# Tiles 1, 2 and 3 as one group behind the mixers, the sample by itself, and its expert rows last

## The chip, the cores and the metric

One core of a Trainium2 chip runs the whole kernel. The metric is the device time of one execution in microseconds (us), the median of three runs. The engines are TensorE (PE in the profile; its weight loads are PEld), VectorE (DVE), ScalarE (ACT), GpSimd (POOL) and SyncE (SP). All five run their own instruction streams and meet at semaphores. Matrix work is done in fp32.

## What is computed

One layer of a decoder for a prompt of 512 tokens and a sample of 8 tokens (one step of eight sequences), with a model width of 1024. The layer has three parts, each with an RMSNorm ahead and a plain residual add behind it, and a last norm follows:

```
h += W_out [ retention heads | sparse-attention heads ](RMSNorm(h))
h += memory attention (4 heads over 256 memory tokens)(RMSNorm(h)) @ w_mo
h += PEER experts (8 heads, 16 of 16384 experts a head)(RMSNorm(h))
y  = RMSNorm(h)
```

The third part sets the time:

```
q = (xc @ wq).reshape(PEER_CHUNK, PEER_HEADS, 2, PEER_DKEY // 2)
s = jnp.einsum('chpd,hpkd->chpk', q, subkeys).astype(jnp.float32)
...
expert = jnp.take_along_axis(cidx, sel, axis=-1)
g = jax.nn.softmax(top, axis=-1)
act = jax.nn.gelu(jnp.einsum('cd,chkd->chk', xc, u[expert]).astype(jnp.float32))
return jnp.einsum('chk,chkd->cd', (g * act).astype(v.dtype), v[expert])
```

Each token needs 128 experts (8 heads of 16), and an expert is a row of u and one of v, 8 KB together. For 520 tokens that is 545 MB of rows which are gathered from device memory. The memory keys and values of the prompt are computed; those of the sample lie in caches of its eight sequences (cache_mem_k, cache_mem_v).

## The kernel before

**Tiles.** Tokens are handled in tiles of 128: tiles 0 to 3 are the prompt, and tile 4 (SAMPLE) holds the sample's 8 rows. The mixers of the prompt come first and fill the first 530 us. What comes behind the mixers (output projection W_out, memory attention, expert queries, key scores, choice of experts) is done in groups of tiles that share one load of the weights: front is tile 0, ahead of the experts; mid is tiles 1 and 2; back is tile 3 and, for the output projection and the memory queries, the sample; tail is the sample alone, for the memory output and the expert queries.

**Pairs.** The expert phase is one hand-written loop over 260 pairs (PAIRS). 256 of them are prompt pairs: pair (n, x) is two of the 16 experts of head n % 8 for the tile n // 8, so a tile takes 64 pairs and its first ones are 0, 64, 128 and 192 if none of the sample's lies ahead. Four are the sample's: each covers two groups of 128 expert rows. Before, these four stand ahead of the last head of tile 3. For each pair POOL issues two indirect gathers (L883), 128 rows of 8 KB each, into a ring of 7 buffers (RING); a buffer is free for the next gather once TensorE has read it (row_free). VectorE makes the dot products with u (L2544, one instruction a gather), ScalarE the gelu, VectorE the coefficients (L2580), and TensorE multiplies them with the rows of v and sums them in PSUM (L1548, 32 instructions a pair for the prompt; L1528 for the sample). At the end of a tile VectorE adds the sums to h (add_sum, 11 instructions); the final norm of a tile and its store follow.

**Steps.** The other stages ride along in that loop. Each engine has a generator background() that yields the number of the pair at which its next piece is due, and advance() runs what is due behind the pair's own instructions. Behind the rows of pair p, TensorE then does the pieces of step p, and only then waits for the coefficients of the next pair:

```
        def advance(steps, last):
            while upcoming.setdefault(steps, 0) <= last:
                upcoming[steps] = next(steps)
```

A group's steps are: output_steps (cat transposes, pieces of W_out: L1149, then row transposes and memory queries), unit_steps (memory attention: a unit is a head of a tile; scores L1172, transposes, values L1181), row_steps (memory output, L1201, and the norm's transposes), expert_steps (expert queries, one head a step, L1214, and key scores, L1228). Between mid and back stand the mixers of the sample (SAMPLE_AT, PAGES_AT, KEYS_AT, VALUES_AT, STATE_AT), and between back and tail the sample's memory attention on the caches (MEM_KEYS_AT, MEM_VALUES_AT).

**Weights.** They go through two halves of a bank, 2 MiB each, filled by SP with load_half (L745) in an order written out by hand (LOADS); each load waits until TensorE has read what the half held. A group's loads are w_out in two halves, w_mq, w_mo, and wq in two halves. SP also stores y (L835) and makes the sample's round trips through memory; it does all in one order.

## Time and profile before

| what | value |
|---|---|
| median of 3 runs | 2049.16 us (2046.89 to 2050.1) |
| profiled execution, its own time | 2048.12 us |
| span of it, first to last instruction | 2046.3 us |
| granted TensorE clock, mean | 0.725 of full speed |
| PE busy, matmul | 1369.4 us, 67% of the span |
| PEld busy, weight loads (beside PE) | 622.2 us, 30% |
| DVE busy | 1296.1 us, 63% |
| ACT busy | 413.4 us, 20% |
| POOL busy | 657.9 us, 32% |
| moved by DMA | 661.02 MB, mean 323 GB/s |

The profiled execution is 1.0 us under the median. The busy shares are means over the mixers (to about 530 us), where TensorE is the busiest, and the expert phase behind them, where most of the bytes move; what a change in one stage is worth has to be read from that stage. The granted clock is the share of full speed that TensorE was given: 1.0 is 2.4 GHz, 0.5 is 1.2 GHz.

### The profile page before, as it was taken

What the parts mean: (1) busy time and instruction counts of PE and PEld (TensorE: products, weight loads), DVE (VectorE), ACT (ScalarE), POOL (GpSimd) and SP (SyncE); (2) the same over time, 40 slices, a digit from 0 to 9 for tenths busy, and PEclk for the clock granted to TensorE, in tenths of its full rate; (3) what the DMA queues carried; (4) which work ended last, traced back from release to release, by engine and by line L of the source; (5) the groups of instructions that cost most, each with busy time, mean ns of one, the idle gap of its engine ahead of it and who ended that gap; (6) DMA issues with size and microseconds to landing.
All of it is one profiled execution on the core that took longest, in us unless ns stands there. A gap on an engine that the chain in (4) does not pass through costs nothing. (4 is left out here: it accounts for less than half of the span.)

```text
span 2046.3 us, 32633 instructions
## 1 busy us (share of the span) xinstructions
PE 1369.4 (67%) x12543; PEld 622.2 (30%) x12543; DVE 1296.1 (63%) x4087; ACT 413.4 (20%) x1262; POOL 657.9 (32%) x560
## 2 busy tenths in 40 slices
PE   7999898887955775357556442755565648577652
PEld 3444765545522242012121110222242214241100
DVE  2301146731677877686776688777767676679756
ACT  3011254632121221012101101021211100211101
POOL 0000000000234444746543344334444433344441
PEclk9999878999976877568656655766687855655565
DMA  8221540064699999989999998999999989999996
GB/s 252 82 82 59 149 156 1 14 216 174 249 416 413 400 415 403 405 363 412 416 409 409 366 401 323 404 415 414 414 412 411 407 349 415 414 406 416 409 402 249
DMA packets 132466, 661.02 MB, mean 323 GB/s; under 512 B 24840, under 2 KB 32296, under 8 KB 65008
## 3 DMA queue, kind: packets, MB, share of 16 engines
q0 software_dynamic: 78016, 562.07, 67.7%
q1 hardware_dynamic: 54200, 96.74, 13.8%
q8 instruction: 100, 1.64, 0.3%
q14 instruction: 54, 0.44, 0.1%
q10 hardware_dynamic: 96, 0.13, 0.0%
HBM read 652.75 MB, written 10.33 MB: 324 GB/s over the span
## 5 line engine op out<-in xcount | busy, mean ns | idle before, releaser
L883 POOL DMA_INDIRECT arena<-in_peer_uv,expert x512 | 610.9, 1193 | 1093.1 <-PE row_sum L1548 711.4
L2544 DVE CUSTOM_DVE_ANT_0 arena<-arena 128x1024 f32<-128x1024 f32 x520 | 637.8, 1227 | 371.5 <-DMA arena<-in_peer_uv,expert 362.8
L1548 PE MATMUL row_sum<-arena 32*32 32x512 f32 x8192 | 446.3, 909 | 591.0 <-DVE arena L2580 561.0
L1548 PEld LDWEIGHTS row_sum<-arena 32*32 32x32 f32 x8192 | 70.3, 125 | 802.1 <-DVE arena L2580 766.7
L1761 ACT ACTIVATE arena<-arena 128x2 f32<-128x2 f32 x260 | 53.3, 205 | 1110.6 <-DVE arena L2544 1110.5
L937 PE MATMUL bank<-arena 128*128 128x512 f32 (+2 forms) x288 | 101.1, 578 | 0.0
L937 PE MATMUL row_sum<-arena 128*128 128x512 f32 (+3 forms) x272 | 96.8, 559 | 0.0
L1214 PEld LDWEIGHTS bank<-arena 128*128 128x128 f32 x448 | 81.4, 254 | 34.7 <-issue 30.8
L1214 PE MATMUL bank<-arena 128*128 128x128 f32 (+2 forms) x448 | 90.4, 358 | 1.5 <-ACT arena L1604 0.8
L1149 PE MATMUL bank<-arena 128*128 128x512 f32 (+1 forms) x160 | 76.6, 628 | 0.7 <-issue 0.7
L1764 ACT ACTIVATE arena<-arena 128x2 f32<-128x2 f32 x260 | 53.3, 205 | 106.2 <-DVE arena L2550 106.1
L858 POOL DMA_INDIRECT arena<-in_cache_cmp_k,blk_idx x2 | 2.0, 1002 | 198.6 <-PE bank L937 198.6
L2563 DVE TENSOR_TENSOR arena<-arena 128x64 f32<-128x64 f32 x256 | 57.6, 225 | 7.3 <-DVE arena L2553 0.2
L937 PEld LDWEIGHTS bank<-arena 128*128 128x128 f32 (+1 forms) x288 | 44.0, 169 | 54.6 <-issue 53.1
L937 PEld LDWEIGHTS row_sum<-arena 128*128 128x128 f32 (+1 forms) x272 | 43.0, 171 | 51.8 <-issue 50.1
L2580 DVE SCALAR_TENSOR_TENSOR arena<-arena 128x64 f32<-128x64 f32 x256 | 56.6, 221 | 0.1
L2550 DVE SCALAR_TENSOR_TENSOR arena<-arena 128x2 f32<-128x2 f32 x260 | 40.6, 156 | 9.1 <-ACT arena L1761 6.0
L1995 DVE TENSOR_TENSOR arena<-arena 128x256 f32<-128x256 f32 (+5 forms) x20 | 6.4, 320 | 61.3 <-ACT arena L1625 61.1
L2544 DVE DVE_READ_ACCUMULATOR2_ANT arena<- 128x1 f32 x520 | 42.6, 82 | 0.0
L1149 PEld LDWEIGHTS bank<-arena 128*128 128x128 f32 (+1 forms) x160 | 27.6, 180 | 48.3 <-issue 48.3
L1666 ACT ACTIVATE arena<-arena 128x128 f32<-128x128 f32 (+3 forms) x64 | 35.4, 555 | 33.4 <-DVE arena L2095 33.3
L2553 DVE TENSOR_TENSOR arena<-arena 128x2 f32<-128x2 f32 x260 | 40.2, 154 | 0.0
(322 smaller groups left out, 1962.2 us busy)
## 6 DMA issues: line engine op xcount, KB each, us to landing
arena<-in_peer_wq SPq DMA_DIRECT2D x8, 2048.0 KB, 28.8
arena<-in_w_in SPq DMA_DIRECT2D x6, 2048.0 KB, 7.9
arena<-in_w_mo SPq DMA_DIRECT2D x4, 2048.0 KB, 19.6
arena<-in_w_out SPq DMA_DIRECT2D x4, 2048.0 KB, 16.1
arena<-in_peer_uv,expert POOLq DMA_INDIRECT x512, 10.4
arena<-in_w_mq SPq DMA_DIRECT2D x3, 2048.0 KB, 29.0
arena<-in_w_out SPq DMA_DIRECT2D x8, 512.0 KB, 14.1
arena<-in_cache_mem_k SPq DMA_DIRECT2D x2, 2048.0 KB, 19.9
```

Of the source, the lines that this page charges most:

```text
L883: pool.indirect_dma_start(out=ring[k], out_offset=None, in_=a["peer_uv"], in_offset=bass.IndirectOffsetOnAxis(ap=idx, axis=0)).then_inc(ro ...
L937: ins = pe.matmul(bank[at:at + R, 0:w], hnT[:, k, t * P:t * P + R], w_last[:, k, :] if last else w_buf[:, i % 2, k, 0:w], start=(k < step) ...
L1149: ins = pe.matmul(banks[b][0:R, :], grp.catT[t][:, k, 0:R], grp.w_out(k, half), start=(k == 0), stop=(k == KC - 1))
L1214: ins = pe.matmul(bank[:, 0:cols.stop - cols.start], grp.wq(k, hh), grp.hnT[:, k, cols], start=(k == 0), stop=(k == KC - 1))
L1548: ins = pe.matmul(row_sum[y][o * QUARTER:(o + 1) * QUARTER, cols], spread[tokens, p % SPREADS, y, :], ring[k][tokens, D + half * 512:D + ( ...
L1761: act.activation(gelu_w[:, c0:c0 + 2], act_p[:, c0:c0 + 2], ACT.Square, scale=GELU_A ** 0.5).then_inc(act_squared, 1)
L1764: act.activation(gelu_w[:, c0:c0 + 2], gelu_w[:, c0:c0 + 2], ACT.Tanh, scale=GELU_B).then_inc(gelu_tanh, 1)
L2544: return dve.tensor_tensor_reduce(out=ring[k][:, 0:D], in0=ring[k][:, 0:D], in1=other, scale=1.0, scalar=0.0, op0=ALU.mult, op1=ALU.add, a ...
L2550: stt(out=gelu_w[:, cols], in0=gelu_w[:, cols], scalar=1.0, in1=act_p[:, cols], op0=ALU.add, op1=ALU.mult).then_inc(gelu_in, 1)
L2553: gate_mark(tt(gated_x[:, cols], act_p[:, cols], half_gate[:, cols], ALU.mult))
L2563: gate_mark(tt(gated_spread[:, p % 2], ident4.unsqueeze(1).broadcast_to((P, 2, QUARTER)), gated_x[:, pair_cols(n, x)].unsqueeze(2).broadca ...
L2580: ins = stt(out=spread[:, p % SPREADS], in0=gelu_w[:, cols].unsqueeze(2).broadcast_to((P, 2, QUARTER)), scalar=1.0, in1=gated_spread[:, p ...
```

## The change

The groups are cut otherwise. mid is now tiles 1, 2 and 3; back is the sample alone, with all its stages, and tail is gone with its loads of w_mo and of both halves of wq. SP loads the memory cache ahead of back's w_mo and wq. mid's stages get their own spacing: 12 output pieces in 8 steps, its units four in three steps (unit_at), merged with the memory outputs of each tile (MID_ROWS) as soon as its units are done, and expert queries of 384 columns, one head a step as before. All stages of the sample get other step numbers. The four pairs of the sample come behind the last head of tile 3; add_sum of tile 3 then runs in the sample's second pair, ScalarE squares tile 3 in the third, loads Sqrt's table ahead of the end, and the sample's sum and final norm are the last work of the kernel.

```diff
-SAMPLE_PAIRS_AT = HEADS - 1
-
-
-def expert_pairs():
-
-    order = []
-    for n in range(HEADS):
-        if n == SAMPLE_PAIRS_AT:
-            order += [(HEADS, x) for x in range(DB // 2)]
-        order += [(n, x) for x in range(TOPK // 2)]
-    return order
-
-
-PAIRS = expert_pairs()
+PAIRS = [(n, x) for n in range(HEADS) for x in range(TOPK // 2)] + [(HEADS, x) for x in range(DB // 2)]
...
-SAMPLE_AT = 46
-PAGES_AT = 51
-KEYS_AT, VALUES_AT, KIND_DONE = (61, 97), (83, 110), (93, 116)
-STATE_AT = 117
-BACK_OUT = 131
-MEM_KEYS_AT = 173
+MID_UNITS = 18
+MID_ROWS = {1: 24, 2: 28, 3: 31}
+MID_QUERIES = 37
+SAMPLE_AT = 50
+PAGES_AT = 53
+KEYS_AT, VALUES_AT, KIND_DONE = (65, 101), (87, 114), (97, 120)
+STATE_AT = 121
+BACK_OUT = 135
+MEM_KEYS_AT = BACK_OUT + 15
 MEM_VALUES_AT = MEM_KEYS_AT + 22
 SAMPLE_ROWS = MEM_VALUES_AT + 10
-HNS_AT = SAMPLE_ROWS + 18
+SAMPLE_QUERIES = SAMPLE_ROWS + 7
+HNS_AT = SAMPLE_QUERIES + 12
 NORM_COLS = 11
 STEPS_DONE = 999
...
-                return 2 * self.tiles[0] + 2 * half + self.tiles.index(t)
+                return 2 * self.tiles[0] + len(self.tiles) * half + self.tiles.index(t)
...
         front = Group(1, (0,), 4)
-        mid = Group(2, (1, 2), 2, (0, 1))
-        back = Group(3, (3, SAMPLE), 2, (1, 0))
-        tail = Group(4, (3, SAMPLE), 2, (0, 1))
+        mid = Group(2, (1, 2, 3), 2, (0, 1))
+        back = Group(3, (SAMPLE,), 2, (1, 0))
...
-        LOADS = [["mid out", "mid mq", "mid wq", "back out", "back mo", "back wq", "keys", "values", "last wq"],
-                 ["front mo", "mid out", "mid mo", "mid wq", "back out", "back mq", "back wq", "keys", "values",
-                  "last mo", "last wq"]]
+        LOADS = [["mid out", "mid mq", "mid wq", "back out", "keys", "values", "back mo", "back wq"],
+                 ["front mo", "mid out", "mid mo", "mid wq", "back out", "back mq", "keys", "values", "back wq"]]
 
...
-        tail.mo_in = load_in(tail.home[1], "last mo")
-        tail.wq_in = [load_in(r, "last wq") for r in tail.home]
...
+        def merged(*chains):
+
+            at = [next(chain) for chain in chains]
+            while min(at) < STEPS_DONE:
+                k = at.index(min(at))
+                yield at[k]
+                at[k] = next(chains[k], STEPS_DONE)
+
+        def unit_at(at, i):
+            return at + 3 * i // 4
+
+        def out_parts(grp, at):
+            order = [(t, half, part) for half in range(2) for t in grp.tiles for part in range(2)]
+            return [(at + (2 * i // 3 if grp is mid else i), *what) for i, what in enumerate(order)]
+
+        def scores_at(grp, at):
+            return [(at + H + 1 + i + (four if i == 2 else 0), t, four) for i, t in enumerate(grp.tiles) for four in range(2)]
...
-            sp.wait_ge(out_done, 4)
+            sp.wait_ge(out_done, 2 + 3)
             load_half(mid.home[0], w_mq)
-            sp.wait_ge(out_done, 6)
+            sp.wait_ge(out_done, 2 + 6)
             load_half(mid.home[1], w_mo_rows)
             sp.wait_ge(qm_done, 2 * HM)
             load_half(mid.home[0], wq[:, :, halves[0]])
-            sp.wait_ge(mo_done, 6)
+            sp.wait_ge(mo_done, 2 + 6)
...
-            sp.wait_ge(out_done, 2 * PT)
+            sp.wait_ge(out_done, 2 * PT + 1)
             load_half(back.home[0], w_mq)
-            sp.wait_ge(out_done, 2 * NT)
-            load_half(back.home[1], w_mo_rows)
-            sp.wait_ge(qm_done, 3 * HM)
-            load_half(back.home[0], wq[:, :, halves[0]])
-            sp.wait_ge(mo_done, 2 * PT)
-            load_half(back.home[1], wq[:, :, halves[1]])
-
-            for piece, (s, v) in enumerate(((qp_done, 2 * H + 4), (qp_done, 3 * H), (m_keyT_done, DB),
-                                            (m_keyT_done, 2 * DB))):
+
+            for piece, (s, v) in enumerate(((out_done, 2 * NT), (qm_done, 3 * HM), (m_keyT_done, DB), (m_keyT_done, 2 * DB))):
                 name, b0 = ("cache_mem_k", "cache_mem_v")[piece // 2], 4 * (piece % 2)
                 sp.wait_ge(s, v)
-                sp.dma_start(bank_rows[1 - piece % 2],
+                sp.dma_start(bank_rows[piece % 2],
                              a[name][0].rearrange("b (p m) h d -> p b (m h d)", m=2)[:, b0:b0 + 4, :]
-                             ).then_inc(bank_in[1 - piece % 2], 16)
+                             ).then_inc(bank_in[piece % 2], 16)
             sp.wait_ge(m_oT_done, PT * HM + 1)
-            load_half(tail.home[1], w_mo_rows)
+            load_half(back.home[1], w_mo_rows)
             sp.wait_ge(m_oT_done, PT * HM + 2)
-            load_half(tail.home[0], wq[:, :, halves[0]])
+            load_half(back.home[0], wq[:, :, halves[0]])
             sp.wait_ge(mo_done, 2 * NT)
-            load_half(tail.home[1], wq[:, :, halves[1]])
-            for i, t in enumerate((0, 1, 2, SAMPLE, 3)):
+            load_half(back.home[1], wq[:, :, halves[1]])
+            for t in range(NT):
                 R = rows_of(t)
-                if t == SAMPLE:
+                if t == PT - 1:
                     sp.wait_ge(gates_ready, 1)
                     for dst, src in ((sc_expert, expert_p[0:64, :]), (sc_gate, best_v[0:64, 0:TOPK])):
                         sp.dma_start(dst.rearrange("b (h k) -> (b h) k", h=H), src).then_inc(scratch_stored, 16)
                     sp.wait_ge(scratch_stored, 80)
                     sp.dma_start(expert_s[:, :], sc_expert.rearrange("b s -> s b"), allow_slow_non_contiguous=True).then_inc(idx_ready, 16)
                     sp.dma_start(half_gate[:, SLOTS:SLOTS + DB], sc_gate.rearrange("b s -> s b"), allow_slow_non_contiguous=True).then_inc(hns_in, 16)
-                sp.wait_ge(y_ready, i + 1)
+                sp.wait_ge(y_ready, t + 1)
                 dst = out["y_prompt"][0, t * P:(t + 1) * P, :] if t < PT else out["y_sample"][:, 0, :]
...
             def output_steps(grp, at):
-                order = [(t, half, part) for half in range(2) for t in grp.tiles for part in range(2)]
-                for i, (t, half, part) in enumerate(order):
-                    yield max(at + i, 0)
-                    if grp is back and i == 1:
-                        cat_transposes(SAMPLE)
+                for when, t, half, part in out_parts(grp, at):
+                    yield max(when, 0)
                     output_piece(grp, t, half, part)
+                done = at + (8 if grp is mid else 7)
                 for i, t in enumerate(grp.tiles):
-                    yield at + 9 + 2 * i
+                    yield done + 2 * i
                     transpose_rows(grp.hn[t][0:rows_of(t)], rows_of(t))
                 for hh in range(HM):
...
-                    yield at + i
+                    yield unit_at(at, i)
...
-            def row_steps(grp, at, tiles):
-                for i, t in enumerate(tiles):
-                    for half in range(2):
-                        yield at + 2 * i + half
-                        if half == 0:
-                            pe.wait_ge(m_oT_ready, HM * min(t + 1, PT) + (t == SAMPLE))
-                        memory_output(grp, t, half)
-                for i, t in enumerate(tiles[:-1]):
-                    yield at + 2 * i + 5
-                    transpose_rows(grp.hn[t], P)
-                yield at + 2 * len(tiles) + 3
-                transpose_rows(grp.hn[tiles[-1]][0:rows_of(tiles[-1])], rows_of(tiles[-1]))
-
-            def expert_steps(grp, at, tiles):
-                cols = slice(grp.at[tiles[0]], grp.at[tiles[-1]] + rows_of(tiles[-1]))
+            def row_steps(grp, t, at):
+                for half in range(2):
+                    yield at + half
+                    if half == 0:
+                        pe.wait_ge(m_oT_ready, HM * min(t + 1, PT) + (t == SAMPLE))
+                    memory_output(grp, t, half)
+                yield at + 5
+                transpose_rows(grp.hn[t][0:rows_of(t)], rows_of(t))
+
+            def expert_steps(grp, at):
                 for hh in range(H):
                     yield at + hh
-                    expert_query(grp, hh, cols)
-                for i, t in enumerate(tiles):
-                    yield at + H + 1 + i
+                    expert_query(grp, hh, slice(0, grp.width))
+                for when, t, four in scores_at(grp, at):
+                    yield when
                     pe.wait_ge(qp_ready, grp.nth * H)
-                    for four in range(2):
-                        key_scores_of(grp, t, four)
+                    key_scores_of(grp, t, four)
 
             def background():
 
-                yield from output_steps(mid, -2)
-                yield from unit_steps(mid, 15, mid.tiles)
-                yield from row_steps(mid, 27, mid.tiles)
-                yield from expert_steps(mid, 35, mid.tiles)
+                yield from output_steps(mid, 0)
+                yield from merged(unit_steps(mid, MID_UNITS, mid.tiles), *[row_steps(mid, t, at) for t, at in MID_ROWS.items()])
+                yield from expert_steps(mid, MID_QUERIES)
...
-                yield from row_steps(tail, SAMPLE_ROWS, (SAMPLE,))
-                yield from expert_steps(tail, SAMPLE_ROWS + 6, (SAMPLE,))
+                yield from row_steps(back, SAMPLE, SAMPLE_ROWS)
+                yield from expert_steps(back, SAMPLE_QUERIES)
...
-                if (n, x) == (HEADS - 1, 5):
-                    mean_square(h[0:DB, SAMPLE, :], hn3[:, SAMPLE, :], x_done, 1, True)
-            mean_square(h[:, PT - 1, :], hn3[:, 3, :], sum_added, 4 * PT, True)
+                if (n, x) == (HEADS, 2):
+                    mean_square(h[:, PT - 1, :], hn3[:, 3, :], sum_added, 4 * PT, True)
+            act.activation(rstd[:, 0:1], eps_col, ACT.Sqrt)
+            mean_square(h[0:DB, SAMPLE, :], hn3[:, SAMPLE, :], x_done, 1, True)
...
-                if n % H == 0 and 0 < n < HEADS and x == 1:
+                if n % H == 0 and n and x == 1:
...
-                if (n, x) == (HEADS - 1, 4):
-                    sample_sum()
-                if (n, x) == (HEADS - 1, 6):
-                    final_norm(SAMPLE)
             pair_spread(p, *previous)
             pair_coefs(p, *previous)
-            add_sum(PT - 1)
             final_norm(PT - 1)
+            sample_sum()
+            final_norm(SAMPLE)
 
 
```

ScalarE's and VectorE's steps are rewritten in the same way to go with TensorE's, and some buffers (key scores, hnT, catT, hn) lie elsewhere.

## Rows read from the trace of the kernel before

**Rows 1.** Part 2 of the page: forty slices of 51 us, TensorE's clock and bandwidth

```profile
PEclk9999878999976877568656655766687855655565
GB/s 252 82 82 59 149 156 1 14 216 174 249 416 413 400 415 403 405 363 412 416 409 409 366 401 323 404 415 414 414 412 411 407 349 415 414 406 416 409 402 249
```

**Rows 2.** VectorE's dots in 756.9:796.9, 1696.3:1785.1 and 1785.2:1843.1 (busy, mean ns | idle)

```profile
L2544 DVE CUSTOM_DVE_ANT_0 arena<-arena 128x1024 f32<-128x1024 f32 x16 | 19.6, 1227 | 9.3 <-DMA arena<-in_peer_uv,expert 9.2
...
L2544 DVE CUSTOM_DVE_ANT_0 arena<-arena 128x1024 f32<-128x1024 f32 x28 | 34.4, 1229 | 31.0 <-DMA arena<-in_peer_uv,expert 31.0
...
L2544 DVE CUSTOM_DVE_ANT_0 arena<-arena 128x1024 f32<-128x1024 f32 x22 | 27.0, 1226 | 13.6 <-DMA arena<-in_peer_uv,expert 13.6
```

**Rows 3.** Windows: stretch, length, busy PE, PEld, DVE, ACT, POOL, clock, DMA, GB/s

```profile
695.70:741.40 45.70, 32.04 (x307) 11.86 (x306) 35.67 (x113) 13.22 (x32) 19.02 (x17) 0.76 1.01 399
741.40:787.80 46.40, 40.42 (x425) 26.53 (x425) 35.02 (x117) 6.07 (x28) 22.87 (x19) 0.98 1.01 417
883.00:922.00 39.00, 22.93 (x276) 8.62 (x292) 34.41 (x99) 8.01 (x24) 19.07 (x16) 0.75 0.86 346
1310.00:1696.20 386.20, 234.61 (x2642) 99.36 (x2640) 279.58 (x905) 68.14 (x234) 153.23 (x132) 0.71 0.99 404
1696.20:1785.00 88.80, 57.23 (x591) 28.40 (x575) 57.24 (x189) 14.00 (x43) 34.64 (x29) 0.58 1.02 414
1785.00:1843.00 58.00, 46.86 (x492) 28.07 (x493) 43.82 (x144) 7.56 (x38) 25.35 (x22) 0.56 1.01 407
2012.10:2046.30 34.20, 8.09 (x128) 1.16 (x128) 21.11 (x45) 8.26 (x17) 3.15 (x3) 0.50 0.40 165
```

**Rows 4.** Timeline of TensorE, mid's expert queries (start us, us, instruction)

```profile
740.24 4.53 PE L1214 MATMUL bank<-arena 128*128 128x256 f32 x16
...
745.79 3.72 PE L1214 MATMUL bank<-arena 128*128 128x256 f32 x16
...
750.61 3.72 PE L1214 MATMUL bank<-arena 128*128 128x256 f32 x16
```

**Rows 5.** Timeline of SP, the last loads of weights and the stores behind them

```profile
1699.91 0.37 SPq L745 DMA_DIRECT2D arena<-in_w_mo  x1
1725.05 22.22 SPq L745 DMA_DIRECT2D arena<-in_peer_wq  x2
1747.32 4.29 SPq L835 DMA_DIRECT2D out_y_prompt<-arena  x2
```

**Rows 6.** Timeline of TensorE, rows of two pairs at the sample's expert queries

```profile
1793.77 2.02 PE L1548 MATMUL row_sum<-arena 32*32 32x512 f32 x32 [0.52 <-DVE arena L2580]
...
1799.23 2.01 PE L1548 MATMUL row_sum<-arena 32*32 32x512 f32 x32
```

**Rows 7.** Timeline of TensorE, mid's memory outputs

```profile
694.73 5.08 PE L1201 MATMUL bank<-arena 128*128 128x512 f32 x8
...
700.81 3.70 PE L1201 MATMUL bank<-arena 128*128 128x512 f32 x8
704.44 1.14 PE L1548 MATMUL row_sum<-arena 32*32 32x512 f32 x32
```

**Rows 8.** Timeline of the end: a dot, a sample sum, add_sum, the table load

```profile
2010.84 1.23 DVE L2544 CUSTOM_DVE_ANT_0 arena<-arena 128x1024 f32<-128x1024 f32 x1 [1.07 <-DMA arena<-in_peer_uv,expert]
...
2012.49 0.67 DVE L2608 TENSOR_TENSOR arena<-arena,bank 8x512 f32<-8x512 f32 x1
...
2031.05 7.73 DVE L2600 TENSOR_TENSOR arena<-arena,row_sum 128x512 f32<-128x512 f32 x11 [2.35 <-PE row_sum L1548]
...
2039.98 1.28 ACT L1593 ACT_TABLE_LOAD   x1
```

**Rows 9.** Timeline of TensorE, the sample's expert rows

```profile
1974.28 8.64 PE L1528 MATMUL bank<-arena 128*8 128x512 f32 x16 [3.15 <-DVE arena L2574]
1984.26 3.60 PE L1528 MATMUL bank<-arena 128*8 128x512 f32 x8 [1.34 <-DVE arena L2574]
```

**Rows 10.** Timeline of VectorE, the first dot

```profile
536.63 1.23 DVE L2544 CUSTOM_DVE_ANT_0 arena<-arena 128x1024 f32<-128x1024 f32 x1 [5.85 <-DMA arena<-in_peer_uv,expert]
```

More of the change, by code:

```diff
@@ L441, in trunk_kernel @@
         back.oT_m = ar.take(HM, back.width)
-        back.m_probs = ar.take(3, NMEM)
-        back.m_probsT = ar.take(2, NMEM)
-        back.hn = {t: hn3[:, t, :] for t in back.tiles}
-        tail.hnT, tail.qT_p, tail.oT_m, tail.hn = back.hnT, back.qT_p, back.oT_m, back.hn
+        back.hn = {SAMPLE: cat[:, SAMPLE, :]}
         ar = base.part(AREA2, AREA2W)
@@ L2245, in output_steps @@
             def output_steps(grp, at):
-                for i in range(4):
-                    half, y = divmod(i, 2)
-                    t = grp.tiles[y]
-                    yield at + 2 * i + 2
-                    residual(grp, out_done, out_added, t, half, grp.out_index(t, half))
-                    if i == 3:
-                        tile_norm(grp, grp.tiles[0], MEM)
-                yield at + 10
-                tile_norm(grp, grp.tiles[1], MEM)
+                pieces = [(t, half) for half in range(2) for t in grp.tiles]
+                adds_at, norms_at = ((1, 3, 4, 5, 7, 8), (7, 9, 11)) if grp is mid else ((2, 4), (6,))
+                todo = sorted([(when, 0, i) for i, when in enumerate(adds_at)] + [(when, 1, i) for i, when in enumerate(norms_at)])
+                for when, which, i in todo:
+                    yield at + when
+                    if which:
+                        tile_norm(grp, grp.tiles[i], MEM)
+                    else:
+                        t, half = pieces[i]
+                        residual(grp, out_done, out_added, t, half, grp.out_index(t, half))
             def unit_steps(grp, at, tiles):
@@ L2264, in unit_steps, with row_steps @@
                         mem_max(grp, units[i - 1])
[L2266 to L2274 removed]
+            def row_steps(grp, t, at):
+                for half in range(2):
+                    yield at + 1 + half
+                    residual(grp, mo_done, mo_added, t, half, 2 * t + half)
+                yield at + 4
+                tile_norm(grp, t, FFN)
             def background():
[L2278 to L2280 removed]
+                yield from output_steps(mid, 0)
+                yield from merged(unit_steps(mid, MID_UNITS, mid.tiles), *[row_steps(mid, t, at) for t, at in MID_ROWS.items()])
                 yield SAMPLE_AT + 4
@@ L2396, in background @@
                 mem_norm(back, PT * HM, ms_probs[0:32, :])
-                yield from row_steps(tail, SAMPLE_ROWS, (SAMPLE,))
+                yield from row_steps(back, SAMPLE, SAMPLE_ROWS)
                 yield STEPS_DONE
```

123 lines of the change are left out of this document (47 added, 76 removed).

## The prediction

> **What bounds the kernel now.** I read the page's forty slices first, then the windows by stage, then the lines of VectorE in two stretches, then the timelines of TensorE and SP, and the end of the timeline last. From slice 12 on the slices show 400 to 418 GB/s, with a few dips, while TensorE's granted clock goes up and down between 0.5 and 0.9 [rows 1]. So behind the first gathers (about 531 us) the kernel is bound by bytes. A pair of expert rows is two gathers of 1 MB; where nothing else is loaded, VectorE's dots stand 2.5 us apart, 16 in 40 us [rows 2], so a pair takes 5.0 us. The figure is a floor: no stretch with more work on the engines is quicker. Everything else that is loaded, and each time that the gathers aren't issued soon enough, comes on top of 260 x 5.0 us.
>
> The reader is to see three such extras in the windows [rows 3]. One is loads: 1696.2 to 1785.0 is at full rate (414 GB/s) and holds 14 pairs [rows 2] in 88.8 us, 18.8 over the floor. Another is add_sum at a tile's end: 883 to 922 falls to 346 GB/s, 6.5 us of bandwidth gone. The third is the end, 34.2 us behind the dots of pair 256.
>
> TensorE isn't the bound in the stretch of mid's expert queries, but near it. At 2.4 GHz, the rows of a pair and one query head (16 instructions of 256 columns) repeat in 750.61 - 745.79 = 4.82 us [rows 4], and the stretch is at 0.98 of the clock and 417 GB/s [rows 3]. This is 0.2 us under the floor. Whoever makes that step wider makes TensorE the bound there; that is the point on which this change turns.
>
> **Part one: three loads less.** The group tail goes, and with it w_mo once and both halves of wq, 3 x 2 MiB. They are issued at 1699.9, 1725.1 and 1746.9 [rows 5]. The 18.8 us over the floor of that stretch hold them and two 0.5 MiB stores of y (the third of that merged row goes out later); the stores are 1.05 MB at 414 GB/s, 2.5 us. The loads thus cost 16.3 us. By bytes alone, 6.29 MB at 414 GB/s, it is 15.2; if the stores had cost nothing, 18.8. I take **-16.3** (15.2 to 18.8). The other loads stay, four each for mid and back plus four of the memory cache. SP's order changes (the keys come ahead of back's w_mo and wq); each has its bank free some six or more steps ahead of its use, and I give that nothing. If the second half of back's w_out, which stands on SP behind the sample's cat round trip (now seven steps ahead of its use, before nine), is late, TensorE's rows stand behind it, and some 3 us are lost.
>
> **Part two: tile 3 goes into mid.** Its instructions are the same in number on ScalarE and VectorE, and on TensorE fewer: queries are 384 wide in place of 256 and, in back, 136 or 128. In back they were hidden: from 1310 to 1696 (66 pairs, loads among them) TensorE was busy in 235 of 386 us [rows 3]. In mid the same 50 or so pairs now carry 12 output pieces for 8, 12 units for 8, 6 memory outputs for 4, and wider queries. TensorE does a pair's rows, then what the step holds, then the next rows; late rows free the ring late, and POOL's gathers stand behind that. How much lateness is free: with the sample's queries at 1.2 GHz TensorE repeats in 1799.23 - 1793.77 = 5.46 us [rows 6] for eight pairs, 0.46 over, 3.7 in all; the stretch of 11 pairs [rows 2] took 58.0 us [rows 3], 3.0 over the floor, of which a store took 1.3. So 1.7 came through and **2.0** were absorbed. I take 2 us off each burst.
>
> - Output pieces. One is eight instructions of 512 columns, as a memory output is: 704.44 - 700.81 = 3.63 us [rows 7], and rows are 1.1; 1.5 a pair make 6.5. Steps 1 to 3 are 1.5 over each, 4.5 less 2: 2.5 us. From step 3 w_mq's load stretches pairs to about the same 6.5, and it covers the rest.
> - Memory queries, steps 14 to 17. 128 columns more: 16 instructions of 512 columns would take 7.3 us, 16 of 256 take 3.72 [rows 4, 7]; midway is 5.5, 1.8 more, and the pair 6.55. Four times 1.55 is 6.2, less 2; the load of wq issued behind the fourth covers that one: 2.6 us.
> - Units and memory outputs, steps 18 to 33. A memory output is 3.63 us, the first 5.08 as the clock was low [rows 7]. A unit is two instructions of 256 columns and six of 128, by the 0.23 us of 256 columns 1.2 us [rows 4]. At step 24 two units and an output meet: 2.4 + 3.6 + 1.1 = 7.1, and the second unit waits for ScalarE's exp in the same step; at step 25 the output waits for the copy that frees its bank. By the order of waits the rows are up to 5 us late, again some 3.5 at step 29: less 2 each, with other steps making up, 3.5 us.
> - Expert queries, steps 37 to 44: 1.55 over eight times. The second load of wq, issued at step 32, stretches pairs until about 38, so two are covered: 9.3 less 2, 7.3 us.
>
> Sum **+16** (bounds: 5, if ring and loads absorb twice what I took; 24, if nothing is absorbed). What mid loses today is replaced by this: 695.7 to 741.4 is at 399 GB/s, 2.0 us under 417: **-2**. VectorE has 75 to 78% in these stretches [rows 3]; a third more units adds some 0.3 us a pair, which fits under TensorE's lateness. The third tile's cat transposes and copies stand ahead of the first rows, in the wait for the first gather.
>
> **Part three: the sample alone.** Its queries at 8 columns cost 3.5 us a head, today and afterwards [rows 6]. They move from steps 211 to 218 to 189 to 196, where add_sum of tile 2 stops VectorE at 193 for 7.7 us; their lateness of 1.7 us goes under that stop: **-1.3**. The state section moves four steps and then touches add_sum of tile 1 at pair 129, beside w_out's load; I leave it at 0 (-3 to +3). The gathers of pages move by two to four pairs on POOL, unchanged in number.
>
> **Part four: the end.** Today the last pair's rows, add_sum (7.73 us), Square, a table load (1.28), the norm and the store follow the last dots [rows 8], to 34.2 us from the dots of pair 256 [rows 3, 8]. Afterwards, from the same dots (T): add_sum of tile 3 from T+0.6 to T+8.3, a dot and the coefficients to T+10. The sample's eight rows took 8.64 + 2 x 3.60 = 15.8 us of TensorE [rows 9], to T+26. The last gather is issued once the first of them is free, T+13.6, and lands about 6 us later (the first one of all: 5.85 of waiting [rows 10]), so it isn't last. Behind add_sum today come 2046.3 - 2038.8 = 7.5 us; without the table load and with two sums of 0.67 for the sample [rows 8] it is 7.5 again: T+33.7. **-0.5** (-1.5 to +12, if all eight rows run at 1.2 GHz, 3.5 us each).
>
> **Sum.** -16.3 + 16 - 2 - 1.3 - 0.5 = -4.1. The profiled execution took 2048.12 us, 1.0 under the median; 2044.0 for it, **2045.0** on the scale of the median.
>
> **The rivals.**
> 1. The bursts are hidden. The ring holds 3.5 pairs, and before the trace shows TensorE near-full at 36 to 44 without loss. With bursts at 5 in place of 16: 2034. Against: the 8-column queries came through with 1.7 of 3.7.
> 2. Slower: bursts begin at 1.2 GHz. They follow light steps, in which the clock fell; the first query head of today took 4.53 for 3.72, the first memory output 5.08 for 3.70 [rows 4, 7]. If a first head runs at 1.2 GHz throughout, it is 5.5 us longer; two such make +11: about 2056. It decides once it exceeds 4 + 4 us, that is one and a half heads. For it: 0.76 of the clock from 695.7 to 741.4 [rows 3]. Against: in today's bursts the clock rose within the first head. The Trainium skill, TensorE: Matmul & The Clock Gate (the HAM clock gate), has the throttled state as the default, which activity releases; that is this rival's rule, and today's first heads agree with it by only 0.8 and 1.4 us.
> 3. The end: sample rows at 1.2 GHz, half of the way +8: about 2053. For: TensorE is idle for the 10 us before them; against: before, the clock rose behind the first row.
> 4. The three loads can't stay by accident: SP issues them no more. That they were hidden is excluded by 414 GB/s.
>
> **How the numbers follow.** Forecast, bursts of 12 to 21: 0.45, 2041 to 2050. Rival 1: 0.20. Rival 2: 0.18. Rival 3: 0.11. A late w_out or another new wait: 0.06, about 2050 to 2056. A measurement of this kernel tells about 0.2%, 4.1 us. Faster than 2045.1: half the forecast (0.24) and rival 1: 0.44. Within: 0.21 of the forecast and 0.10 of the rest: 0.31. Slower than 2053.3: most of rival 2 and parts of the last two: 0.25. The range leaves out the deep ends of rivals 1 and 2: 2034 to 2057; the forecast's own is 2041 to 2050.
>
> **What would show it.** SP with three loads fewer behind the memory cache; pairs of 5.0 us there. In mid, dots 6.4 to 6.6 us apart for the pairs about three behind the steps 39 to 44, TensorE without a wait in them, and DMA rates under 380 GB/s; if these stay at 415, the bursts are hidden. Query heads of 10 us would be rival 2. At the end, eight sample rows of 1.75 us behind the first, or of 3.5. What would make it wrong most likely: the 2 us, and waits between engines within one step.

## The result and the profile after

| | before | with the change |
|---|---|---|
| median of the runs on one chip | 2049.63 us (2046.89 to 2051.49, 4 runs) | 2061.73 us (2058.65 to 2065.07, 4 runs) |
| ratio to before, 95% interval | | 1.0072 (1.0048 to 1.0095) |
| profiled execution, span | 2046.3 us | 2056.8 us |
| second dot of pair 0 ends at | 541.4 us | 539.0 us |
| second dot of pair 255 ends at | 2007.1 us | 2018.5 us |

The change makes the kernel 12 us slower, where 4 us faster was forecast, and the time lies above the range, which ended at 2057. Of the 10.5 us between the spans, -2.4 lie ahead of the first dot (in the mixers and tile 0's stages, whose work is the same; over the runs below that dot ends anywhere from 535.9 to 544.2), +13.8 between the dots of pairs 0 and 255, and -0.9 behind them. So the question is what became of the loads that were saved.

One measure answers it for every stretch: the bandwidth lost, which is its length times (1 - rate / 416 GB/s), as the prediction read it in [rows 3]. The stretches are cut at the ends of the second dots of the same pairs in both kernels. First the windows of the kernel before, for pairs 0 to 7 (mid's output pieces), 15 to 19 (memory queries), 23 to 31 (units and memory outputs) and 35 to 47 (expert queries and key scores):

```profile
541.40:583.60 42.20, 29.77 (x273) 10.26 (x272) 37.91 (x131) 6.96 (x21) 13.53 (x13) 0.89 1.02 413
628.30:654.10 25.80, 12.24 (x141) 4.00 (x141) 17.77 (x68) 3.62 (x15) 9.87 (x9) 0.57 1.02 411
674.10:716.20 42.10, 30.95 (x305) 11.69 (x304) 33.66 (x114) 8.26 (x31) 17.58 (x17) 0.84 1.00 400
741.40:803.30 61.90, 49.14 (x575) 31.39 (x573) 46.44 (x151) 11.61 (x44) 30.01 (x25) 0.94 1.01 411
```

The same pairs with the change, and the end, from the second dot of pair 256:

```profile
539.00:582.80 43.80, 40.48 (x263) 15.29 (x264) 36.56 (x129) 5.68 (x20) 14.45 (x12) 0.92 0.95 371
630.10:655.80 25.70, 24.09 (x217) 11.19 (x215) 16.27 (x60) 4.17 (x14) 8.88 (x9) 1.00 0.93 349
681.10:726.50 45.40, 37.11 (x358) 17.75 (x357) 38.86 (x131) 16.00 (x54) 19.44 (x17) 0.92 0.92 354
750.00:828.60 78.60, 66.19 (x584) 33.28 (x584) 47.88 (x155) 13.47 (x43) 32.00 (x26) 0.87 0.88 337
...
2023.40:2056.80 33.40, 15.52 (x32) 2.88 (x32) 20.67 (x47) 8.47 (x18) 3.15 (x3) 0.76 0.41 162
```

The reader is to see the last column fall and TensorE's busy time (the number behind the length) come near the length of the stretch: 40.5 of 43.8 us, 24.1 of 25.7. In the other two TensorE also waits (37.1 of 45.4, 66.2 of 78.6). In lost bandwidth:

| stretch | before | with the change | more | forecast |
|---|---|---|---|---|
| pairs 0 to 7, output pieces | 0.3 | 4.7 | 4.4 | 2.5 |
| 15 to 19, memory queries | 0.3 | 4.1 | 3.8 | 2.6 |
| 23 to 31, units and memory outputs | 1.6 | 6.8 | 5.2 | 3.5 - 2 |
| 35 to 47, expert queries | 0.7 | 14.9 | 14.2 | 7.3 |
| sum | 2.9 | 30.5 | 27.6 | 13.9 |

So mid gave away 27.6 us more, twice what was forecast, and that alone turns the sign. From pair 55 to pair 255 the two kernels lose nearly the same, about 45 and 46 us. One trace is not exact: with the change and in the runs below that leave a stretch's code alone, it loses 2.5 to 4.7 us (pairs 0 to 7), 4.1 to 5.4 (15 to 19), 6.4 to 7.2 and once 9.7 (23 to 31), and 14.8 to 15.8 (35 to 47). The dots of pairs 40 to 47 (VectorE, the lines of 773.2 to 828.7) wait for rows for 23.5 us in all and stand 3.5 us apart, where [rows 2] had 2.5:

```profile
L2511 DVE CUSTOM_DVE_ANT_0 arena<-arena 128x1024 f32<-128x1024 f32 x16 | 19.6, 1227 | 23.5 <-DMA arena<-in_peer_uv,expert 23.5
```

The wait is named as one for DMA, but the gathers are late because the ring is not free: TensorE's timeline has no gap from the first head on. The part shown begins with the rows of pair 36 and ends with those of 44 and 45:

```profile
760.03 2.02 PE L1532 MATMUL row_sum<-arena 32*32 32x512 f32 x32 [2.60 <-DVE arena L2547]
765.26 7.73 PE L1210 MATMUL bank<-arena 128*128 128x384 f32 x16 [3.20 <-ACT arena L1588]
772.92 1.14 PE L1532 MATMUL row_sum<-arena 32*32 32x512 f32 x32
773.99 5.44 PE L1210 MATMUL bank<-arena 128*128 128x384 f32 x16
779.36 1.14 PE L1532 MATMUL row_sum<-arena 32*32 32x512 f32 x32
780.43 5.44 PE L1210 MATMUL bank<-arena 128*128 128x384 f32 x16
...
812.63 5.44 PE L1210 MATMUL bank<-arena 128*128 128x384 f32 x16
818.01 2.37 PE L1532 MATMUL row_sum<-arena 32*32 32x512 f32 x64
```

Three things are to be seen, against [rows 4]: a step now repeats in 6.44 us (780.43 - 773.99); the first head took 7.73 us, not 5.44, as the clock was low (granted 0.70 over the head, 1.00 in the next); and TensorE stood 3.20 us ahead of it for ScalarE. (The pieces of step p stand ahead of the rows of pair p, behind those of pair p - 1, and not behind the rows of pair p as it was put in the section on the kernel.)

SP's timeline behind the memory cache has one w_mo and two halves of wq and no load after them, against [rows 5]; the page has 654.72 MB moved in place of 661.02:

```profile
1585.84 0.37 SPq L748 DMA_DIRECT2D arena<-in_w_mo  x1
1609.79 23.72 SPq L748 DMA_DIRECT2D arena<-in_peer_wq  x2
1633.56 3.75 SPq L831 DMA_DIRECT2D out_y_prompt<-arena  x2
```

And the end, answering to [rows 8, 9] (timeline; T, the end of the dots of pair 256, is 2023.5):

```profile
2023.93 7.72 DVE L2567 TENSOR_TENSOR arena<-arena,row_sum 128x512 f32<-128x512 f32 x11
...
2033.35 11.93 PE L1512 MATMUL bank<-arena 128*8 128x512 f32 x24 [10.13 <-DVE arena L2541]
...
2046.54 3.60 PE L1512 MATMUL bank<-arena 128*8 128x512 f32 x8 [1.27 <-DVE arena L2541]
...
2050.18 1.27 DVE L2575 TENSOR_TENSOR arena<-arena,bank 8x512 f32<-8x512 f32 x2 [2.39 <-PE bank L1512]
```

### The profile page after: what moved, and what is told of

Read it like the earlier page. It is cut to its first block and busy times, and to the rows that moved or that the text cites. A ratio compares the mean times of both kernels' runs of the same rounds, so it can differ in the third digit from the quotient of the medians.

```text
span 2056.8 us, 32365 instructions
## 1 busy us (share of the span) xinstructions
PE 1376.0 (67%) x12415; PEld 600.0 (29%) x12415; DVE 1297.1 (63%) x4087; ACT 415.0 (20%) x1255; POOL 659.9 (32%) x560
## 2 busy tenths in 40 slices
DMA packets 129857, 654.72 MB, mean 318 GB/s; under 512 B 24792, under 2 KB 32248, under 8 KB 62400
## 5 line engine op out<-in xcount | busy, mean ns | idle before, releaser
L1532 PE MATMUL row_sum<-arena 32*32 32x512 f32 x8192 | 459.1, 936 | 593.2 <-DVE arena L2547 562.9
L1210 PE MATMUL bank<-arena 128*128 128x8 f32 (+2 forms) x320 | 83.6, 412 | 4.7 <-ACT arena L1588 4.0
L1210 PEld LDWEIGHTS bank<-arena 128*128 128x128 f32 x320 | 61.4, 256 | 42.3 <-issue 22.3
L1159 PE MATMUL bank<-arena 128*128 128x8 f32 (+2 forms) x160 | 40.9, 404 | 1.1 <-ACT arena L1588 1.1
## 6 DMA issues: line engine op xcount, KB each, us to landing
arena<-in_w_out SPq DMA_DIRECT2D x8, 512.0 KB, 14.2
```

The source lines that it names most:

```text
L1159: ins = pe.matmul(bank[:, 0:grp.width], grp.w_mq()[:, k, hh * P:(hh + 1) * P], grp.hnT[:, k, :], start=(k == 0), stop=(k == KC - 1))
L1210: ins = pe.matmul(bank[:, 0:cols.stop - cols.start], grp.wq(k, hh), grp.hnT[:, k, cols], start=(k == 0), stop=(k == KC - 1))
L1532: ins = pe.matmul(row_sum[y][o * QUARTER:(o + 1) * QUARTER, cols], spread[tokens, p % SPREADS, y, :], ring[k][tokens, D + half * 512:D + ( ...
```

## The experiments

Four theories were in play. **A**: a burst on TensorE costs all that it holds beyond 5.0 us a pair, nothing is absorbed. **A2**, formed after the first four runs: as A, but with the burst's own waits and its cold first head in the sum, and about 2.4 us absorbed. **B**: the low clock at a burst's start is what costs. **C**: emptied rings, or new waits elsewhere, are the larger part.

### The queries of tile 3 taken out of the burst

```diff
+        LATE = (45, 45, 47, 47, 48, 48, 49, 49)
+                steps = [(at + hh, 0, hh, slice(0, 2 * P)) for hh in range(H)]
+                steps += [(LATE[hh], 2, hh, slice(2 * P, 3 * P)) for hh in range(H)]
...
-                        pool.wait_ge(qp_done, 2 * H)
+                        pool.wait_ge(qp_done, 3 * H)
```

> Tile 3's expert queries are taken out of the heads at steps 37 to 44, which are 256 columns wide again, and come 128 wide, two a step, at steps 45 to 49; the key scores of tiles 2 and 3 follow at step 50. All work is done. Theory A (a burst of TensorE costs all of its time beyond 5.0 us a pair; nothing is absorbed): eight steps of 4.82 us in place of 6.44, then about 4.8 to 5.3 a step, so 11 to 13 us come back, 2061.7 to about 2049 to 2051. Theory B (what costs is the first head at 1.2 GHz, 7.73 us for 5.44, not the width): a first head still starts cold, so less than 2 us come back. Theory C (the ring runs empty behind a burst and its refill is the larger part): some 5 us come back, as the end of the burst stays.

Measured: 2053.02 us (median of 7; before 2045.22 on that chip), ratio 1.0041 (1.0024 to 1.0057). The windows of pairs 35 to 47 and 47 to 55:

```profile
749.80:816.70 66.90, 55.21 (x595) 36.19 (x596) 47.83 (x153) 12.38 (x45) 29.64 (x25) 0.86 0.98 393
816.70:863.80 47.10, 27.46 (x411) 16.50 (x409) 32.16 (x107) 9.53 (x35) 23.55 (x23) 0.78 0.96 380
```

The first lost 3.7 us in place of 14.9, so 11.2 came back there, as A has it and B and C do not. The second lost 4.1 where the change loses 1.0: the key scores of tile 3 were one step later, SP reads the sample's rows only behind them, and TensorE stood 12.77 us for these small transfers (4.38 with the change):

```profile
765.00 5.46 PE L1227 MATMUL bank<-arena 128*128 128x256 f32 x16 [3.20 <-ACT arena L1605]
...
854.43 0.31 PE L1366 MATMUL bank<-arena 64*64 64x64 f32 x1 [12.77 <-DMA arena<-sc_gates]
```

The wait of 3.20 us and the cold first head (5.46 for 3.72) are still there, 4.9 us together, enough for the 3.7. In the time less came back than A expected: by the two ratios (1.0072 and 1.0041) 6.4 us with an interval of about 6 to either side, in place of 11 to 13; by the traces it is 11.2 less the 3.1 that the second stretch gave away.

### The same heads, narrower, at their old steps

```diff
+                wide = min(cols.stop - cols.start, 2 * P)
                 for k in range(KC):
-                    ins = pe.matmul(bank[:, 0:cols.stop - cols.start], grp.wq(k, hh), grp.hnT[:, k, cols],
+                    ins = pe.matmul(bank[:, 0:wide], grp.wq(k, hh), grp.hnT[:, k, 0:wide],
```

> Leaves out the columns of tile 3 in the expert queries on TensorE (256 columns, not 384; ScalarE still copies 384, so tile 3 works with stale values). Everything else stays at its step. Theory A: the eight steps are 4.82 us each, and the stretch of pairs 36 to 51 loses 13 to 14 us less than with the change, as before (0 to 1 us of loss left). Theory B: a first head of 5.3 us in place of 3.7 is left, and at most 2 us come back. Theory C: with no backlog there is no refill either; it can't be told from A here.

One run, 2049.0 us. Pairs 35 to 47:

```profile
755.10:822.70 67.60, 53.31 (x573) 33.84 (x575) 47.89 (x155) 12.92 (x43) 30.21 (x25) 0.83 0.98 396
```

3.3 us lost: 11.6 came back, less than the 13 to 14 that A expected, as the wait and the cold start stay. The width of the heads is the larger part.

### How much lateness is absorbed

```diff
+                for when, count in ((221, 4), (225, 6), (229, 8), (233, 10), (239, 12), (240, 12), (241, 12), (242, 12), (243, 12), (244, 12)):
+                    yield when
+                    bank = claim(0)
+                    for k in range(count):
+                        pe.matmul(bank[:, :], ident, bank_half[0][:, k % KC, :], start=True, stop=True)
```

> Adds matmuls of 512 columns that compute nothing used where only pairs run: 4, 6, 8 and 10 in steps 221, 225, 229 and 233, and 12 in each of steps 239 to 244. At 1.2 GHz (0.86 us each) the single ones hold TensorE 3.4, 5.2, 6.9 and 8.6 us, against 2.96 us in which it waits for VectorE in such a pair, so the next rows are 0.5, 2.2, 3.9 and 5.6 us late. Theory A (nothing is absorbed, as the dots run 5.0 us apart and the ring just suffices): the dots lose these 0.5, 2.2, 3.9 and 5.6 us, within 0.5. The forecast's step (2 us of each burst are absorbed): 0, 0.2, 1.9 and 3.6. The run of six repeats in about 6.3 us at 2.4 GHz once the clock is up: A says 1.3 us each for five, and some 7 for the first at 1.2 GHz, 13 to 14 in all; the forecast's step 2 less.

One run, 2104.29 us. Each of these matmuls runs as two instructions, so the holds were longer than planned, and the clock rose within them. TensorE's timeline has their true lengths:

```profile
1844.88 4.80 PE L1506 MATMUL bank<-arena 128*128 128x512 f32 x8
...
1865.25 6.58 PE L1506 MATMUL bank<-arena 128*128 128x512 f32 x12
...
1886.27 8.03 PE L1506 MATMUL bank<-arena 128*128 128x512 f32 x16
...
1908.29 10.67 PE L1506 MATMUL bank<-arena 128*128 128x512 f32 x20
...
1944.09 11.56 PE L1506 MATMUL bank<-arena 128*128 128x512 f32 x24
```

Less the 2.96 us in which TensorE waits anyway, the four single holds are 1.8, 3.6, 5.1 and 7.7 us too long. Pairs 221 to 224 took 20.3 us with the hold and 20.3 without, 225 to 228 21.0 and 21.0, 229 to 233 27.8 and 25.6, 234 to 238 30.1 and 25.2: losses of 0, 0, 2.2 and 4.9 us. So a hold that makes the rows up to 3.6 us late costs nothing, and of a longer one some 3 us are absorbed. A falls; the forecast's "2 us off each burst" was near. The run of six held 11.56 us and then repeated in 11.59 a step (rows included), so that the rows behind it started 41.5 us late; pairs 240 to 249 took 88.4 us in place of 51.3, 37.1 more: 4.4 absorbed. It is one allowance for a run, not one for each step.

### The clock at the start of the burst

```diff
+                if grp is mid:
+                    for when, count in ((at - 3, 4), (at - 2, 4), (at - 1, 6), (at, 6)):
+                        yield when
+                        pe.wait_ge(*grp.wq_in[0])
+                        bank = claim(3)
+                        for k in range(count):
+                            pe.matmul(bank[:, :], ident, grp.w_mq()[:, k, :], start=True, stop=True)
```

> Adds 20 matmuls of 512 columns that compute nothing used (4, 4, 6 and 6 in steps 34 to 37) ahead of the first wide expert query, so that TensorE is busy and its clock up when the burst begins. Theory A: the first head takes 5.44 us in place of 7.73 and the rows before it are 1 us earlier, so the burst costs 2 to 4 us less, some 10 to 12 of 14.4 stay. Theory B: most of the 14.4 us of the burst goes.

One run, 2071.37 us. The warm-up was too large: two instructions a matmul, and those of the three steps ahead came in one piece (28 instructions, 12.20 us), as the generator reaches them only behind step 36.

```profile
761.27 12.20 PE L1338 MATMUL bank<-arena 128*128 128x512 f32 x28
...
779.73 5.34 PE L1210 MATMUL bank<-arena 128*128 128x384 f32 x16
```

The first head ran at 5.34 us, so B's cure was there, and the stretch still lost 22.6 us (306 GB/s in 85.5 us). As the warm-up itself held TensorE, this run alone does not decide on B. The size of the cold start was then tried with a warm-up that fits into the wait:

```diff
+                    for k in range(2):
+                        pe.matmul(bank[:, :], ident, grp.w_mq()[:, k, :], start=True, stop=True)
```

> Adds four matmul instructions of 512 columns that compute nothing used, 3.4 us at 1.2 GHz, in step 37, where TensorE otherwise waits 3.2 us for that copy; nothing else moves. If the busy time ahead of it raises the clock, the first head takes 5.4 to 6 us in place of 7.73 and the pairs 36 to 47 lose about 2 us less; the price of the cold start is then shown. If the clock stays, the first head is 7.7 again and the loss is the same or 0.3 us more.

One run, 2058.11 us. TensorE's timeline, and the window of pairs 35 to 47:

```profile
762.57 2.90 PE L1337 MATMUL bank<-arena 128*128 128x512 f32 x4
765.72 5.41 PE L1210 MATMUL bank<-arena 128*128 128x384 f32 x16 [0.25 <-ACT arena L1594]
```

```profile
750.80:826.40 75.60, 66.38 (x588) 33.11 (x588) 47.84 (x153) 13.57 (x43) 31.11 (x26) 0.93 0.89 340
```

The head took 5.41 us in place of 7.73; the stretch lost 13.8 us in place of 14.9 (14.8 to 15.8 where its code is the same). The cold start is real, 2.3 us on TensorE, of which 1 to 2 came back; with it gone nearly all of the loss is still there, which excludes B as the larger part.

### One step later

```diff
-MID_QUERIES = 37
+MID_QUERIES = 38
```

> Only MID_QUERIES is 38 in place of 37: the eight wide heads and their key scores come one step later. With the change TensorE stood 3.2 us ahead of the first head for ScalarE's copy of tile 3's norm, which is due in the same step. Theory A2: the burst shrinks from 55.95 to about 53 us, and pairs 36 to 47 lose 3 us less (11.5 in place of 14.4). If the wait is covered by something else, nothing changes there.

One run, 2059.24 us. The first head, and the windows of pairs 23 to 31, which the edit doesn't touch, and 35 to 47:

```profile
770.46 6.17 PE L1210 MATMUL bank<-arena 128*128 128x384 f32 x16
```

```profile
679.10:727.70 48.60, 39.52 (x356) 19.04 (x354) 38.67 (x131) 15.89 (x54) 18.84 (x16) 0.82 0.85 333
752.80:824.40 71.60, 61.84 (x528) 29.30 (x530) 47.84 (x153) 11.51 (x39) 27.16 (x24) 0.87 0.93 357
```

The second lost 10.2 us in place of 14.9, 4.7 less (about 3 were expected). The wait of 3.20 us for ScalarE's copy is gone, and the first head, now right behind the rows of pair 37, took 6.17 us in place of 7.73, 1.6 less; together 4.8. So the wait was a cost of the burst, with part of the cold start beside it. The time hardly moved, as the first lost 9.7 us in place of 6.8, at a granted clock of 0.82 for 0.92, and pairs 47 to 55 lost 3.5 for 1.0.

### The other three bursts

The memory queries of mid split, 256 columns at steps 14 to 17 and tile 3's 128 at 18 to 20:

```diff
+        LATE_MEM = (18, 19, 19, 20)
...
-                    memory_query(grp, hh)
+                    memory_query(grp, hh, slice(0, 2 * P) if grp is mid else None)
...
+            def late_memory():
+                for hh in range(HM):
+                    yield LATE_MEM[hh]
+                    memory_query(mid, hh, slice(2 * P, 3 * P))
```

> Only the memory queries of mid are split: 256 columns at steps 14 to 17, tile 3's 128 columns at 18, 19, 19 and 20; the first load of wq is therefore issued three steps later. Theory A2: the burst of 25.75 us for four steps (5.75 over, less 2.4 = 3.4) becomes 19 us, under 20, so the loss of pairs 16 to 19 (3.6 us) goes but for 0.5. A rival: the load of wq, which starts behind the fourth query, no longer lies under the burst, and the gain is given back: 0 to 1 us.

One run, 2050.91 us, of which 3.1 come from a first dot that ends at 535.9. Pairs 15 to 19 lost nothing (417 GB/s), in place of 4.1, and 19 to 23 lost 0.2: the rival is excluded.

```profile
626.80:647.90 21.10, 19.60 (x235) 13.07 (x204) 16.28 (x62) 3.58 (x15) 8.83 (x9) 1.00 1.01 417
```

The output pieces, three in step 0 while TensorE waits for the first rows:

```diff
-            return [(at + (2 * i // 3 if grp is mid else i), *what) for i, what in enumerate(order)]
+            return [(at + ((0, 0, 0, 1, 2, 3, 4, 4, 5, 6, 6, 7)[i] if grp is mid else i), *what) for i, what in enumerate(order)]
```

> Only the output pieces of mid move: three in step 0, where TensorE waits 3.8 us for the first rows, then 1, 1, 1, 2, 1, 2, 1 in steps 1 to 7 (before: two in step 0, then 1, 2, 1, 2, 1, 2, 1). Theory A2: one piece (3.6 us) less behind step 0; the loss of 4.2 us in pairs 4 to 7 falls by 2 to 3.5 us. A rival: the pieces aren't what is lost there, but the load of w_mq, which waits for the fifth piece's end; then it stays within 1 us.

One run, 2059.2 us. Pairs 0 to 7 lost 0.1 us in place of 4.7 (2.5 to 4.7 where their code is the same); more came back than expected, and the load of w_mq, which still lies in this stretch, is excluded as the cause.

```profile
541.80:581.90 40.10, 39.07 (x285) 14.43 (x294) 36.42 (x127) 5.68 (x20) 13.58 (x12) 1.00 1.02 415
```

Tile 1's memory outputs one step later:

```diff
-MID_ROWS = {1: 24, 2: 28, 3: 31}
+MID_ROWS = {1: 25, 2: 28, 3: 31}
...
-                yield from merged(unit_steps(mid, MID_UNITS, mid.tiles), *[row_steps(mid, t, at) for t, at in MID_ROWS.items()])
+                yield from merged(*[row_steps(mid, t, at) for t, at in MID_ROWS.items()], unit_steps(mid, MID_UNITS, mid.tiles))
```

> Only tile 1's memory outputs come at steps 25 and 26 in place of 24 and 25, so that neither meets two units in its step; VectorE does a step's residuals ahead of its units. Theory A2: the pairs 24 to 31 lose 2 us less than the 5.1 with the change. If the waits between the engines within a step (exp, copies) are the cause, and not the two units with an output, the loss stays at 4.5 or more.

One run, 2058.89 us. Pairs 23 to 31 lost 6.2 us, 0.6 less than with the change and next to the 6.4 of a run with the same code; the expected 2 did not come:

```profile
679.70:725.80 46.10, 36.67 (x357) 17.33 (x355) 38.48 (x131) 15.22 (x52) 17.30 (x16) 0.93 0.96 360
```

What this stretch loses is not the meeting of two units and an output alone. How it divides between the waits within a step and the clock stays open.

### The loads by themselves

```diff
-            load_half(tail.home[1], w_mo_rows)
-            sp.wait_ge(m_oT_done, PT * HM + 2)
-            load_half(tail.home[0], wq[:, :, halves[0]])
-            sp.wait_ge(mo_done, 2 * NT)
-            load_half(tail.home[1], wq[:, :, halves[1]])
```

> The kernel before without the three loads of its group tail; the sample's memory output and expert queries work on whatever the banks hold, everything else is as it was. Both theories: 14 to 16 us less than before, by 6.29 MB at 414 GB/s and what the trace of the change shows between pairs 200 and 215 (15 us less). If the loads were partly hidden: 5 to 10.

2032.29 us (median of 4; before 2049.8 on that chip), ratio 0.9914 (0.9892 to 0.9937). Pairs 200 to 215 took 85.1 us:

```profile
1702.00:1787.10 85.10, 67.70 (x694) 34.63 (x664) 65.69 (x217) 15.21 (x52) 39.17 (x32) 0.56 1.00 401
```

The kernel before has 1701.7 to 1801.7 for the same pairs, 100.0 us. From pair 0 to pair 255 the trace has 1451.6 us against 1465.7: 14.1 for the loads. Without them this stretch is at 401 GB/s and loses 3.1 us of bandwidth (0.2 before, at 415), so part of what the loads took was time that stands free without them.

### All bursts spread

The three edits of queries, memory queries and pieces together, tile 1's outputs at 25, and

```diff
+MID_QUERIES = 36
+        LATE = (44, 44, 46, 46, 47, 47, 48, 48)
...
-                    pe.wait_ge(hnT_ready, 2 * norms[0])
+                    pe.wait_ge(hnT_ready, 2 * (norms[0] - (cols.stop == 2 * P)))
```

so that the heads of tiles 1 and 2 don't wait for tile 3's norm, and its key scores come no later than with the change.

> The change with its bursts spread, all work done: tile 3's expert queries apart (128 wide, two a step, at 44 and 46 to 48), the wide heads back to 256 columns, one step earlier (36 to 43) and no longer waiting for tile 3's norm; memory queries 256 wide at 14 to 17 and tile 3's 128 wide at 18 to 20; the output pieces of mid three in step 0 and then at most two; tile 1's memory outputs one step later. Theory A2 (a burst costs what TensorE holds beyond 5.0 us a step, its waits and its cold first head counted, less about 2.4 us): of the 27.7 us that mid lost, 14 of the queries, 3.4 of the memory queries, 1.5 of the pieces and 2 of the memory outputs come back, some 6 us stay; so 20 us under the change and 7 to 9 under the kernel before. Theory C (each added step brings a new wait elsewhere, as the 12.8 us for the sample's rows in the run with late queries): 10 us under the change at most, no better than before.

2036.27 us (median of 6; before 2049.8 on that chip), ratio 0.9937 (0.9920 to 0.9953): faster than both kernels. The four stretches:

```profile
543.50:584.10 40.60, 39.06 (x281) 14.52 (x295) 36.49 (x129) 5.68 (x20) 14.05 (x12) 1.00 1.02 416
630.60:651.90 21.30, 19.80 (x235) 13.04 (x207) 16.38 (x62) 3.58 (x15) 8.49 (x9) 1.00 1.00 403
674.20:722.00 47.80, 36.12 (x353) 17.14 (x351) 38.92 (x133) 15.11 (x52) 17.30 (x16) 0.93 0.97 378
745.20:808.80 63.60, 57.31 (x627) 39.40 (x628) 47.79 (x155) 12.66 (x47) 29.89 (x25) 0.93 1.01 415
```

They lose 0.0, 0.7, 4.4 and 0.2 us, 5.3 in place of 30.5, with the same work and the same number of columns on TensorE (the 4.4 of the units and memory outputs stay open). The loads stay saved, so the time falls below before. This shows that the placing of the work was the cause, and not its amount.

## Why the prediction was wrong

The mechanism was the one forecast, and the balance it named, three loads against bursts on TensorE, is the one that decided; one side of it, part two, was taken at half its size. By its steps:

**Part one, the loads, -16.3.** Right in kind, 2 us too large: 14.1 by the trace with the loads alone taken out, under the lower bound of 15.2. By the medians it is 17.5, with an interval (13 to 22) that holds both.

**Part two, the bursts, +16 - 2.** This is the step that failed: 14 forecast, 27.6 measured. Its pieces fared differently. "I take 2 us off each burst" was near (3 in the probe of single holds, 4.4 in its run, 3.1 in the queries by the count below). The length of a wide head was right too (6.44 us a step for 6.55). What failed was the list of what else is in a burst:

- *The cover by loads.* The expert queries had 3.1 us taken off because the second load of wq "stretches pairs until about 38". With the change the dots of pairs 38 and 39 are already 5.0 us apart: the load had landed when the burst began. Likewise the memory queries had their fourth step covered by a load that SP issues only behind it.
- *The wait ahead of the first head*, 3.2 us for the copy of tile 3's norm, due in the same step. The prediction names such waits as what could make it wrong, but has no term for them in the queries. In the run one step later 4.7 us came back, with 1.6 of them at the first head.
- *The cold first head*, 7.73 us for 5.44. It stood among the rivals, with a chance of 0.18 and at 5.5 us for each of two; a smaller price belonged into the sum: 2.3 us of TensorE here, of which 1 to 2 came back in the run that warmed it, and 1.1 in the memory queries (6.49 for 5.44). The Trainium skill, TensorE: Matmul & The Clock Gate (The HAM clock gate), has the low clock as the default and activity as what releases it; the traces here agree, with 7.73 us behind a wait (granted clock 0.70 over the head) and 5.41 behind 2.90 us of other matmuls (1.00).

So the queries come to 3.2 + 7.73 + 7 x 5.37 + 7 x 1.07 = 56.0 us from the end of the rows ahead to the start of the last ones (5.37 is from a head's start to that of the rows behind it, 1.07 from there to the next head). Without work between them it is 2.96 + 7 x 5.0 = 38.0, so these rows were 18.0 us late, and 14.9 were lost. The output pieces were forecast at 2.5 over the kernel before and cost 4.4, and three of them in step 0 bring that back. Units and memory outputs were forecast at 3.5, of which today's loss of 2 was to be replaced, and cost 5.2 more; no run shows which of their waits that is.

**Part three, the sample alone, -1.3.** Not contradicted, but too small to be shown: taken as time less bytes at 415 GB/s, pairs 184 to 223 are 0.9 us shorter, while over the runs that leave this stretch as the change has it the bandwidth lost in it varies by 2 us. The state section, taken at 0 (-3 to +3), came out at +0.8 over pairs 120 to 135 in the same way.

**Part four, the end, -0.5.** Near in its steps: add_sum from T+0.4, the first sample row at T+9.9, the last sum at T+26.7, the end at T+33.3 (forecast T+33.7). Against 34.2 before it is -0.9.

**The rivals.** That the bursts are hidden (2034) is the farthest from what came; spread out, they nearly are. The cold start was a part, not the cause. The sample's rows did start slow, but 24 instructions, six rows, took 11.93 us, 2.0 a row and not 3.5. The range, up to 2057, took the upper bound of the bursts (24 for 16: 2053) and the cold heads (2056) one at a time; together they give 2064, and the result lies between.

## What to carry to other kernels

Where a ring of buffers links a bound transfer to an engine with time to spare, count the engine's time per step, not per stage: mid had enough of it in 50 pairs, and lost 30 us in some 30 of them. A burst costs its span from the last rows ahead to the next free step, waits and the cold first instructions included, less what the pairs take anyway and less one small allowance (2 to 4 us here) for the whole run. Before a load is booked as a cover, look up when it lands; and the cure for a burst is to split it by what is needed first, as tile 3's queries were wanted more than 100 pairs later than tile 1's.

## What the runs showed of the hardware beside that

- The same stretch of the same code (pairs 23 to 31) had a granted clock of 0.82 in one run and 0.91 to 0.93 in others, and lost 9.7 us in place of 6.4 to 7.2.
- Ten small transfers of the sample's rows and gates are issued while the gathers fill the queues. TensorE went on 13.4 us behind the last issue with the change (845.05 to 858.40) and 12.6 us with the late queries (841.83 to 854.43). With one step between the two schedules it stood 4.38 us for them in the first and 12.77 in the second.
- A matmul of 512 columns (fp32) stands in these traces as two instructions (4 in the source, x8 in the timeline); whoever counts holds by the source is off by a factor of two.
